# A quarter of a dense expert product replaced by rows gathered per token, for the first 128 tokens of a PEER layer

## What was changed

The dense product keeps columns 512 to 2047 for both token tiles. The first 512 columns of token tile 0 are gathered one token at a time: 128 rows by 512 columns, multiplied on TensorE in fp32 by a matrix that holds that token's gates in one of 32 columns (`pick_val`); four tokens go to the four column groups of one PSUM bank. `vh` becomes one buffer of 1536 columns, handled in pieces of 512 and 1024, and is released by `vh_used`, ahead of the `vl` product. Several semaphores are merged under other names.

```diff
+        DG = 512
+        DR = D - DG
+        vh = alias("v_high", ring_at + 4 * 3 * DR, DR)
+        vn = [ringf[:, n * DR:(n + 1) * DR] for n in range(3)]
+        PIECE = [slice(0, DG), slice(DG, DR)]
+        tb = [ringf[:, 4 * DR + DG * n:4 * DR + DG * (n + 1)] for n in range(4)]
-        vacc = wk(X + NI, 1, DG)[:, 0, :]
+        vacc = ps[4]
+        pick_val = wk(X + NI, 5, TS)
...
-                sp.dma_start(vn[n], v_v[:, b, :].rearrange("a b d -> a (b d)") if not isinstance(b, int) else v_v[:, b, :]
-                             ).then_inc(sem(f"nat_row_in{n}"), 16)
+                src = v_v[:, b, DG:D]
+                sp.dma_start(vn[n], src if isinstance(b, int) else src.rearrange("a b d -> a (b d)")).then_inc(sem(f"nat_row_in{n}"), 16)
...
+            def token_rows(g):
+                for j in range(4):
+                    if g >= 1 and j == 0:
+                        pool.wait_ge(sem("tb_used"), g)
+                    t = TS * j + g
+                    pool.indirect_dma_start(tb[j], None, v_rows.rearrange("e (c d) -> (e c) d", d=DG),
+                                            bass.IndirectOffsetOnAxis(ap=idx[:, t:t + 1], axis=0)).then_inc(
+                        sem(f"g_in{j}"), 16)
...
             pool.wait_ge(sem("idx_ready"), 10)
+            token_rows(0)
+            pool.wait_ge(sem("ex3_copied"), 6)
+            for g in range(32, 64):
+                onehots(g, (3,))
...
                 if b + 3 < P:
                     late_rows(b + 3)
+                if b % 4 == 3 and b // 4 + 1 < TS:
+                    token_rows(b // 4 + 1)
...
-                for hf in range(2):
+                for hf, banks_of in enumerate(((1,), (2, 3))):
...
-                            for c in range(i * (1 - hf), 2):
-                                pe.matmul(ps[4 * i + 2 * hf + c], a, vh[:, hf, 512 * c:512 * c + 512],
-                                          start=first and a is a_h, stop=False)
+                            for c in banks_of:
+                                m = pe.matmul(ps[4 * i + c], a, vh[:, DG * (c - 1):DG * c], start=first and a is a_h, stop=False)
+                    m.then_inc(sem("vh_used"), 1)
...
+            def four_tokens(g, first, last):
+                for j in range(4):
+                    pe.wait_ge(sem(f"g_in{j}"), g * 16 + (16 * turns.count(j) + 16))
+                pe.wait_ge(sem("pick_val_ready"), g + 1)
+                for j in range(4):
+                    m = pe.matmul(ps[0][TS * j:TS * (j + 1), :], pick_val[:, j, :], tb[j], start=first, stop=last)
+                m.then_inc(sem("tb_used"), 1)
+
+            for b in range(6):
+                tile(b, b % 2, b % 3, b == 0, False)
+                if b == 3:
+                    four_tokens(0, True, False)
...
+            def token_gates(g):
+                if g >= 1:
+                    act.wait_ge(sem("tb_used"), g)
+                    o.do(act.copy(pick_val[:, 0:4, g - 1], pick_val[:, 4, 0:4]))
+                o.do(act.copy(pick_val[:, 0:4, g], ex3[:, 2, g:P:TS]), sem("pick_val_ready"))
...
                     if b >= 1:
-                        act.wait_ge(sem("v_done"), 2 * b + hf - 1)
-                    o.do(act.copy(vh[:, hf, :], vn[b % 3][:, 1024 * hf:1024 * hf + 1024]), sem("vh_done"))
+                        act.wait_ge(sem("vh_used"), 2 * b + hf - 1)
+                        act.wait_ge(sem("vl_done"), 2 * b + hf - 1)
+                    o.do(act.copy(vh[:, PIECE[hf]], vn[b % 3][:, PIECE[hf]]), sem("vh_done"))
...
+            v.wait_ge(sem("ex3_copied"), 3)
+            o.do(v.scalar_tensor_tensor(idx[:, 0:P], ex3[:, 1, 0:P], float(PK), ex3[:, 0, 0:P], ALU.mult, ALU.add))
```

More of the change, by code:

```diff
@@ L647, in sp_mlstm @@
         def sp_mlstm(sp):
-            sp.wait_ge(sem("sout_ready"), 1)
+            sp.wait_ge(sem("aside_copied"), 1)
             for q, (a, b) in enumerate(((5, 10), (6, 11))):
@@ L1126, in build @@
         v_v = v_rows.rearrange("(b a) d -> a b d", a=PK)
-        vh = alias("v_high", ring_at + 16384, 2, 1024)
-        vn = [ring[:, 0, 0:D], ring[:, 0, D:2 * D], ring[:, 1, D:2 * D]]
-        vl = [alias(f"v_low{n}", ring_at + at, 2, 1024) for n, at in enumerate((0, 8192, 16384 + 8192))]
+        DG = 512
+        DR = D - DG
+        ringf = ring[:].rearrange("p a b -> p (a b)")
+        vh = alias("v_high", ring_at + 4 * 3 * DR, DR)
+        vn = [ringf[:, n * DR:(n + 1) * DR] for n in range(3)]
+        vl = [alias(f"v_low{n}", ring_at + 4 * n * DR, DR) for n in range(3)]
+        PIECE = [slice(0, DG), slice(DG, DR)]
         otok = wk(19700, 2, D)
-        DG = 512
         vb = [low[:, KD * T + 2 * D:KD * T + 2 * D + DG], wk(O_OH + 2048, 1, DG)[:, 0, :]]
         vb.append(alias("late_row", sb_at["rstd"], DG, dt=F32))
-        vacc = wk(X + NI, 1, DG)[:, 0, :]
+        tb = [ringf[:, 4 * DR + DG * n:4 * DR + DG * (n + 1)] for n in range(4)]
+        vacc = ps[4]
+        pick_val = wk(X + NI, 5, TS)
         val2 = wk(X + NI + DG, 1, TS)[:, 0, :]
@@ L1146, in v_in @@
             def v_in(b, n):
-                sp.dma_start(vn[n], v_v[:, b, :].rearrange("a b d -> a (b d)") if not isinstance(b, int) else v_v[:, b, :]
-                             ).then_inc(sem(f"nat_row_in{n}"), 16)
+                src = v_v[:, b, DG:D]
+                sp.dma_start(vn[n], src if isinstance(b, int) else src.rearrange("a b d -> a (b d)")).then_inc(sem(f"nat_row_in{n}"), 16)
             sp.wait_ge(sem(f"g_in{turns[NG - 1]}"), 16 * (uses[NG - 1] + 1))
-            for n, r in enumerate((3, 4, 6)):
-                wait_row_read(sp, last_use[r])
+            for n, held_by in enumerate(((3,), (3, 4), (4, 5))):
+                for r in held_by:
+                    wait_row_read(sp, last_use[r])
                 v_in(n, n)
@@ L1197, in product @@
                 pool.tensor_tensor(row, row, ctok[k // P], ALU.mult).then_inc(sem("prod_ready"), 1)
[L1199 to L1210, removed]
             def late_rows(k):
@@ L1226, in sample_rows @@
                     sem(f"s_in{n % 2}"), 16)
-            pool.wait_ge(sem("idx_ready"), 10)
+            for n in range(NG + 4):
+                if n < NG:
+                    gather(n)
+                product(n - 4)
+            pool.wait_ge(sem("dot_done"), by_dve[NG])
+            pool.wait_ge(sem("pool_sum"), by_pool[NG])
+            pool.wait_ge(sem("idx_ready"), 10)
+            token_rows(0)
+            pool.wait_ge(sem("ex3_copied"), 6)
+            for g in range(32, 64):
+                onehots(g, (3,))
+            pool.wait_ge(sem("g_done"), 64)
             sample_rows(0)
@@ L1273, in pe_query @@
                 if c == 0:
-                    pe.wait_ge(sem("key_in"), 16)
+                    pe.wait_ge(sem("side_in"), 32)
                     for g in range(2):
@@ L1347, in tile @@
                     pe.wait_ge(sem("vl_done"), b * 2 + (hf + 1))
                     for i in range(2):
-                        for c in range(i * (1 - hf), 2):
-                            m = pe.matmul(ps[4 * i + 2 * hf + c], act_h[:, slot, i * P:(i + 1) * P],
-                                          vl[n][:, hf, 512 * c:512 * c + 512], start=False, stop=last)
+                        for c in banks_of:
+                            m = pe.matmul(ps[4 * i + c], act_h[:, slot, i * P:(i + 1) * P],
+                                          vl[n][:, DG * (c - 1):DG * c], start=False, stop=last)
@@ L1360, in pe_peer @@
+            for b in range(6):
+                tile(b, b % 2, b % 3, b == 0, False)
+                if b == 3:
+                    four_tokens(0, True, False)
+            with pe.Fori(0, (PK - 8) // 12) as i:
+                for j in range(6, 18):
+                    tile(i * 12 + j, j % 2, j % 3, False, False)
+                    if j % 4 == 3:
+                        four_tokens(i * 3 + j // 4, False, False)
+            for b in range(PK - 2, PK):
                 tile(b, b % 2, b % 3, False, b == PK - 1)
+            four_tokens(TS - 1, False, True)
@@ L1523, in gates_high @@
                 o.do(act.copy(act_h[:, b % 2, :].rearrange("p (i t) -> p i t", t=P), dense[:, :, b, :]), sem("ah_done"))
+            def token_gates(g):
[3 more added lines that the diff above has]
+                o.do(act.copy(pick_val[:, 0:4, g], ex3[:, 2, g:P:TS]), sem("pick_val_ready"))
             gates_high(0)
+            token_gates(0)
             for b in range(PK):
+                if b % 4 == 1 and b > 1:
+                    token_gates(b // 4)
                 if b == ADD0 - 1:
-                    act.wait_ge(sem("s_dots"), 1)
+                    act.wait_ge(sem("sums_ready"), 1)
                     o.do(act.activation(val[:, COLS[2]], val[:, COLS[2]], ACT.Gelu_apprx_tanh, scale=rcol[:, 2:3]),
@@ L1539, in act_peer @@
             act.wait_ge(sem("v_done"), 2 * PK)
+            act.wait_ge(sem("tb_used"), TS)
             for c in range(4):
@@ L1688, in dve_peer @@
             dots(NG)
```

(43 more changed lines are left out.)

## What the kernel has to compute

```python
    idx = e1 * PEER_KEYS + e2                       # (T, 8, 16) expert numbers
    g = jax.nn.softmax(vs, axis=-1)
    ...
        ub = jnp.take(U, ib, axis=0)
        act = jax.nn.gelu(jnp.einsum('thkd,td->thk', ub, xb).astype(f32)) * gb
        vb = jnp.take(V, ib, axis=0)
        return jnp.einsum('thk,thkd->td', act.astype(V.dtype), vb).astype(c.dtype)
```

## Baseline

| what | value |
|---|---|
| median of 3 runs | 2190.03 us (2188.7 to 2192.92) |
| profiled execution, its own time | 2186.9 us |
| its span | 2185.2 us |
| granted TensorE clock, mean | 0.833 |
| busy, share of the span: TensorE, VectorE, ScalarE, GpSimd | 70%, 83%, 42%, 37% |
| read from HBM | 606.56 MB, 283 GB/s over the span |
| chain that ended last, TensorE lines 1345 and 1350 | 18% and 9% of the span |
| 1 MB blocks of V, issue to landing, median | 7.4 us |

### One profiled run, no edit

One profiled execution on the slowest core, in us unless ns is written; L12 is line 12 of the kernel. 1 busy time (PEld: TensorE's weight loads), 2 busy tenths in 40 slices (PEclk: granted clock), 3 DMA queues, 4 the chain that ended last, 5 costly groups with the idle time before them and its releaser, 6 DMA issues. The chain is left out here.

```text
span 2185.2 us, 24783 instructions
## 1 busy us (share of the span) xinstructions
PE 1538.4 (70%) x8013; PEld 1277.1 (58%) x8013; DVE 1803.7 (83%) x2803; ACT 910.2 (42%) x1620; POOL 817.5 (37%) x560
## 2 busy tenths in 40 slices
PE   8999999999986000000222224899999999999898
PEld 6777777779986000000211123788878777777698
DVE  5588782687678899888899987799999999999676
ACT  3200003333433121212887785644444444444544
POOL 0000000000004787887777776644444444443000
PEclk9999999989997555555555556999999999999899
DMA  7333432556648999999999994599999999998353
GB/s 205 97 116 119 150 123 88 169 166 193 174 145 341 358 422 381 407 416 382 397 420 392 417 420 203 195 376 372 376 373 372 362 373 370 368 368 342 116 160 120
DMA packets 238879, 619.60 MB, mean 284 GB/s; under 512 B 26388, under 2 KB 172436, under 8 KB 180628
## 3 DMA queue, kind: packets, MB, share of 16 engines
q0 software_dynamic: 56320, 369.13, 42.2%
q1 hardware_dynamic: 182484, 249.61, 33.9%
HBM read 606.56 MB, written 12.13 MB: 283 GB/s over the span
## 5 line engine op out<-in xcount | busy, mean ns | idle before, releaser
L1536 ACT CAST v_high<-ring 128x1024 fp32r<-128x1024 f32 x256 | 269.4, 1053 | 325.9 <-PE ps L1350 201.9
L1743 DVE TENSOR_TENSOR v_low<-ring,v_high 128x1024 fp32r<-128x1024 f32 x256 | 310.2, 1223 | 18.6 <-ACT v_high L1536 13.3
L273 PE MATMUL ps<-low,ring 128*128 128x288 f32 x1280 | 312.9, 408 | 5.3 <-ACT low L2171 4.1
L1345 PE MATMUL ps<-v_high,act_h 128*128 128x512 f32 x896 | 292.9, 396 | 2.6 <-ACT v_high L1536 2.6
L1345 PE MATMUL ps<-v_high,act_l 128*128 128x512 f32 x896 | 292.4, 396 | 0.0
L273 PEld LDWEIGHTS ps<-low,ring 128*128 128x128 f32 x1280 | 244.3, 191 | 72.8 <-issue 5.9
L1320 PE MATMUL ps<-work 128*128 128x128 f32 x512 | 105.6, 372 | 228.9 <-ACT work L1465 216.9
L1350 PE MATMUL ps<-v_low,act_h 128*128 128x512 f32 x896 | 253.6, 399 | 3.0 <-DVE v_low L1743 3.0
L1581 DVE CUSTOM_DVE_ANT_0 ring<-ring,ps 128x2048 f32<-128x2048 f32 x100 | 227.3, 2278 | 28.8 <-DMA ring<-in_peer_u,work 28.1
L1328 PE MATMUL ps<-ident,work 128*128 128x128 f32 x6 | 1.8, 440 | 350.7 <-DVE work L1645 350.7
L1320 PEld LDWEIGHTS ps<-work 128*128 128x128 f32 x512 | 90.4, 266 | 244.4 <-ACT work L1465 226.4
(11 more groups left out here) (438 smaller groups left out, 3668.7 us busy)
## 6 DMA issues: line engine op xcount, KB each, us to landing
ring<-in_peer_v SPq DMA_DIRECT2D x128, 1024.0 KB, 7.4
ring<-in_w_in SPq DMA_DIRECT2D x20, 2048.0 KB, 8.2
ring<-in_w_out SPq DMA_DIRECT2D x16, 1024.0 KB, 5.8
ring<-in_w_ple_gate SPq DMA_DIRECT2D x16, 1024.0 KB, 5.7
out<-work SPq DMA_DIRECT2D x37, 256.0 KB, 3.1
work<-in_state_mlstm_C SPq DMA_DIRECT2D x32, 256.0 KB, 4.8
ring<-in_peer_w_q SPq DMA_DIRECT2D x8, 1024.0 KB, 5.5
ring<-in_w_glu SPq DMA_DIRECT2D x4, 1024.0 KB, 5.0
```

The source lines that it names most:

```text
L273: m = pe.matmul(ps[2 * s + c][:, 0:T], ring[:, s, k * WB + c * P:k * WB + (c + 1) * P], rhs[:, k, :], start=(k == 0), stop=(k == kt - 1))
L1345: pe.matmul(ps[4 * i + 2 * hf + c], a, vh[:, hf, 512 * c:512 * c + 512], start=first and a is a_h, stop=False)
L1536: o.do(act.copy(vh[:, hf, :], vn[b % 3][:, 1024 * hf:1024 * hf + 1024]), sem("vh_done"))
L1743: o.do(v.tensor_tensor(vl[b % 3][:, hf, :], vn[b % 3][:, 1024 * hf:1024 * hf + 1024], vh[:, hf, :].bitcast(F32), ALU.subtract), sem("vl_do ...
```

## A guess before measuring

TensorE, the bound before, would fall to about 4.44 us a tile, about 60 us less; with transfers needing 4.77 us (4.58 at 400 GB/s), it expected 4.65 to 4.7 us, some 30 us less: 2160 us, range 2128 to 2194.

## Measured

Run time stayed within half a per cent, up by 0.49%.

The changed kernel takes 2198.22 us (median of 13 runs, 2190.38 to 2208.97) against 2189.55 us before (13 runs): a ratio of 1.0049, 95% interval 1.0035 to 1.0064, so it is 8.7 us slower by the medians, and by the interval between 7.7 and 14 us. The profiled run after took 2208.97 us (span 2207.4 us, mean clock 0.824) and is the slowest of the 13, so its trace shows the loss larger than the median does: the span grew by 22.2 us.

A forecast was written before the change was run, and what follows sets the result against it.

The forecast's parts named there:

- the one on GpSimd: Dense stage, gather issue: four more gathers every four tiles, 1.65 us each; next late row waits, 18 to 19 us per four tiles.
- The side named as the strongest against the forecast: Dense stage: doubled 2 KB packets and blocked issue of late rows hold a tile at 5.0 us, 2200 us; slower: chance 0.18.
- The rest of the sum: Dense stage as a whole: 4.65 to 4.7 us a tile, some 30 us less, 2160 us.
- TensorE's saving: Dense product: 89 us of matmuls removed, 30 us added; about 4.93 to 4.44 us a tile, about 60 us less.
- The ceiling of the transfers: DMA queues in the dense stage: 385 GB/s when full, so 1.83 MB a tile need 4.77 us; at 400 GB/s 4.58.
- The token gather's issue: GpSimd in the dense stage: issuing each new gather takes 1.65 us, where a full-row gather takes 1.0.

## Afterwards

### Why the prediction was wrong

The forecast was 2160 us, in a range from 2128 to 2194, with a chance of 0.73 for faster. The time is 2198.2 us against 2189.6 before, slower by 0.49%.

**The main cause.** GpSimd issues all gathers in program order, and the change puts four token gathers, behind a wait for TensorE, ahead of the gather of the sample tokens' next row. In the second half of the dense stage (tiles 65 to 127) that row is then issued 4.9 us after its buffer is free on average and 10.6 at most (1.1 on average before), VectorE waits for it (50.6 us in all, 1.2 before), and TensorE's matmuls wait for VectorE (40.9 us, 3.0 before). The second half takes 347.6 us instead of 315.7; the first half, where the delay is smaller, gains 11.5 us and still has 29.5 us of such waits. With nothing changed but the order of these two issues in each tile, the kernel takes 2153.4 us: 44.8 us less, and 1.45% below the kernel before. The reverse holds too: with every second sample gather of the first half moved behind the token gathers, the changed kernel goes up to 2245.9 us. The bytes of the token gathers make the delay dearer: with three quarters of them left out of the computation, the order of the changed kernel costs 15.0 us instead of 44.8.

**The step that failed** is the one on GpSimd. The forecast saw that the four new gathers come only once TensorE has used the last four, and that what follows waits behind them; it worked that out for the late row, the gather of 128 x 512 a tile (18 to 19 us per four tiles), and found it bearable, as it is: VectorE waits for late rows 3.5 us in all over the stage. The other gather that GpSimd issues behind the four, the 1 MB row of a sample token, it gave no delay and no wait at all. That row has two buffers and is due again about three tiles after its buffer is free, some 14 us; in one round of the trace after, from 1757 us on, 9.3 us until its issue and 8.5 us to its use make 17.8, and VectorE stands for 4.1 us. Of the 9.3 us, 2.1 are the wait for TensorE and 6.4 the issue of the four token gathers. The side named as the strongest against the forecast had the blocked issue in it, at 2200 us, but laid it to late rows and 2 KB packets; that its figure is 2 us from the measured one is luck.

**The rest of the sum came near, in part by luck.** With only the sample gather issued ahead of the token gathers, the stage takes 4.71 us a tile and the kernel 2153.4 us, where the forecast had 4.65 to 4.7 and 2160. But the first half's 4.78 us still hold 29.4 us of waits for sample rows, and the second half's 4.63 are not set by the transfers, as the forecast had it.

**TensorE's saving was real.** The forecast took away 384 matmuls of 0.233 us and added 0.93 us for each group of four tokens. The group measured 1.00 us, from its first start to the start of the matmul behind it (1.07 us to its modelled end). This is one group, eight records because each fp32 product leaves two, and the matmul behind it:

```profile
1759.86 1.07 PE L1377 MATMUL ps<-ring,work 128*32 128x512 f32 x8
1760.86 0.50 PE L1362 MATMUL ps<-v_high,act_h 128*128 128x512 f32 x1
```

With the sample gather issued first, the second half takes 291.6 us against 315.7 before, 4.63 us a tile where the forecast had 4.44 for TensorE alone; TensorE is busy for 285.5 of the 291.6 us. TensorE's weight loads stand idle for "issue" for 40.4 us there from 1400 to 1980 us, 15.6 of them in the second half, and for 3.3 us in the same stretch of the kernel before. What makes that, and whether it is the rest, was not tried.

**The ceiling of the transfers was set too low.** Reckoning 385 GB/s as a full queue, the forecast gave 4.77 us a tile to the transfers (4.58 at 400 GB/s) and let them take half of the saving. With the sample gather issued first the core moves 394 GB/s over 280 us of the second half (402 in two stretches of 100 us when the sample tokens' dots also come one tile later), and that half is no faster when three quarters of the token bytes are left out (291.3 against 291.6 us). So the ceiling worked out from 373 GB/s at a DMA share of 0.97 came out at least 4% too low, 385 against 402. The Trainium skill's page "DMA: Bandwidth & Descriptors", section "Where 436 GB/s comes from", puts the ceiling of the paths into SBUF at 435 GB/s and one core's share of HBM at about 358; these traces, at 394 to 402 GB/s in the stage, pass the second figure and stay below the first. The token gather's issue was also set too high: 1.65 us, measured 1.28 on average.

**The clock made it worse.** In the second half after, TensorE is granted 0.93 of full speed on average, a mixture of 2.4 and 1.2 GHz, after waits for VectorE of up to 6.8 us. In the round below it waits 4.18 us, and the matmuls behind the wait start 0.43 us apart instead of 0.23; the granted clock is 1.00 from 1720 to 1730 us and 0.66 from 1730 to 1740:

```profile
1727.31 0.40 PE L1362 MATMUL ps<-v_high,act_l 128*128 128x512 f32 x1
1731.89 1.22 PE L1367 MATMUL ps<-v_low,act_h 128*128 128x512 f32 x2 [4.18 <-DVE v_low L1791]
1732.91 1.05 PE L1362 MATMUL ps<-v_high,act_h 128*128 128x512 f32 x2
1733.76 1.05 PE L1362 MATMUL ps<-v_high,act_l 128*128 128x512 f32 x2
```

In that half it is busy for 305.2 us with 1252 recorded matmuls, where with the sample gather issued first 1254 take 285.5 us at 1.00. So up to 20 us of the second half's loss in that trace are slower matmuls and not waits themselves. The Trainium skill says in "TensorE: Matmul & The Clock Gate", section "HAM oscillation", that a wait for data can throttle TensorE, so that the work behind it starts at the low clock; the traces agree, 0.93 with the stalls and 1.00 with the sample gather issued first.

### What to carry to other kernels

Adding gathers to an engine that issues in order changes the date of every gather behind them. For each one write down when its buffer is free, what stands between that and its issue, how long it takes to land, and when it is due; a wait in front of a burst counts in full, and so does the issue of the burst (here 2.1 and 6.4 us). Put the gather with the least slack first, and the burst, which has four tiles of time, behind it. And where an engine waits for rows while the DMA share falls, look first at when they were issued: here the order of issue was worth 44.8 us, and with the order mended three quarters of the token bytes were worth 9.9.

### What the runs showed of the hardware

- A mix of 6 KB block rows, 2 KB and 8 KB gathered rows ran at 394 to 402 GB/s on one core, above the 373 that the stage before used from 1600 to 1700 us.
- Four fp32 products of 32 columns by 512 on four column groups hold TensorE for 1.00 us, from the first start to the start of the matmul behind them: as long as 4.3 fp32r matmuls of 128x512 at 0.233 us.
- With a quarter of the token bytes the sample gather behind the token gathers costs 15.0 us, with all of them 44.8: in this stage the price of a late issue depends on the bytes beside it. With fewer bytes both parts of the delay shrink, until the issue from 8.9 to 6.9 us and from there to the use from 8.1 to 7.3, on average over the eleven sample gathers of the second half that share a tile with token gathers; which of the two matters more was not tried.
